# Prompt attention: value products before the next unit's scores, masks written into the empty score bank first, scales and the release of the result bank before the maxima

## The chip, the cores and the metric

One core of one Trainium2 chip runs the whole program. The metric is the time of one execution on the device, in microseconds (us). The profile is one further execution of the same program, recorded by the hardware profiler.

## The reference, cut to what matters

The program is one step of a hybrid decoder layer. Only the prompt's sparse attention is touched by the change: 1,024 prompt tokens, 8 query heads over 2 key/value groups, head size 64, and three branches per query, whose results are weighted by gates and added.

```
p_c = masked_softmax(q @ kc.T, pos_c <= pos_q);  o_c = p_c @ vc     # 63 compressed blocks
p_s = masked_softmax(q @ k_sel.T, causal);       o_s = p_s @ v_sel  # selected blocks
p_w = masked_softmax(q @ kw.T, last 512 keys);   o_w = p_w @ vw     # sliding window
return gates[..., 0:1] * o_c + gates[..., 1:2] * o_s + gates[..., 2:3] * o_w
```

With 1,024 tokens there are 16 blocks of 64 and 16 may be selected, so the selected branch is full causal attention.

## The kernel before, in words

`block_attend_prompt` works through 32 **units** (i, j): a tile of 128 queries (i, from 7 down to 0) and a pair of heads (j, one head of each key/value group g). The keys of a unit lie in two **segments**: segment 0 has the selected branch (i+1 tiles of 128 keys), segment 1 the window branch (up to five tiles) and the 63 compressed keys. A segment is cut into **pieces** of at most 512 columns for each g. For i of 4 and more each segment has two pieces: in segment 0 four tiles without a mask and then the remaining i-3 tiles, the last with the causal mask; in segment 1 four tiles with the edge mask and then one tile with the causal mask together with the compressed keys and their mask. For i of 2 and less each segment is one piece; for i = 3 the compressed keys are a piece of their own.

Each piece goes through four engines:

- TensorE, `score`: the products of queries and keys (line 1441, operand shape 64\*128) go into one of two score buffers `S` in PSUM, taken in turn. The masks are added as products with an identity in bf16 (line 1452, shape 128\*64). A piece n may be written when the exponentials of piece n-2 are done: `pe.wait_ge(exp_done, n - 1)`.
- VectorE, `maxima`: the row maxima of the piece (line 1543; line 1547 joins two pieces).
- ScalarE, `exps`: the exponentials into SBUF (line 1654). Those of a branch start when the maxima of all its pieces are there. `exp_done` counts pieces.
- TensorE, `turn`: transposes of the probabilities in groups of four tiles (line 1469, shape 128\*128); VectorE or ScalarE copies them out (line 1523); TensorE, `weigh`: the value products (line 1486, shape 128\*64) add up in the one PSUM bank `total_of`.

The scale of a unit (1 over the sum, times the gate) is made by VectorE (`scales`, lines 1559 to 1565), spread over 384 columns by GpSimd (line 1617), and transposed as the last entry of the unit's segment 1 (line 1463). `finish` (line 1573) multiplies a unit's results by it, and thereby frees `total_of`: the first value product of the next unit waits for `fin_done`.

Each engine runs its instructions in the written order. TensorE is one segment ahead with the scores: while it turns and weighs segment k of unit u it scores segment k of unit u+1. Its order, for each segment: the first group's transposes, the scores and masks of unit u+1, the value products of the group before, then the second group's transposes, and so on. In VectorE's order `finish` of the unit before stands behind `maxima`, and `scales` behind all of segment 0.

Of the kernel before, what the change touches and what calls it, by code (L numbers as in the profile page):

```python
# [23 lines left out]
P = 128  # L24
# [1298 lines left out]
def block_attend_prompt(nc, L, PS, C, k_gain, qT, kT, kcT, kv_cmp, R, gates, oaT):  # L1323
# [6 lines left out]
    with ctx:  # L1330
        sem = L.signals.named("a_")
        masks_ready, pad_zeroed, spread_ready, s_done, max_done, exp_done, sc_ready, tp_done, act_pt, dve_pt, pv_done, fin_done, o_done, dve_step, pool_step = map(
            sem, ("masks", "pad", "spread", "s", "max", "exp", "sc", "tp", "act_pt", "dve_pt", "pv", "fin", "o", "dve_step", "pool_step"))
# [9 lines left out]
        ident16, causal16, edge16 = (T2(f"a_{n}16", [P, P], BF16) for n in ("ident", "causal", "edge"))  # L1343
# [4 lines left out]
        S = [PS[8][:, 1024 * n:1024 * n + 1024].rearrange("p (g n) -> p g n", g=2) for n in range(2)]  # L1348
# [3 lines left out]
        def window(i):  # L1352
            return max(0, i - NWT)
# [13 lines left out]
        def width(part):  # L1367
            return part[3] * P if part[0] else NCP
# [27 lines left out]
        piece_base = [0]  # L1396
# [16 lines left out]
        @block.tensor  # L1413
        def _(pe):
            def score(u, k):
                i, j = units[u]
                seg = pieces(i)
                n = piece_base[u] + k * len(seg[0])
                masked = []
                for piece in seg[k]:  # L1420
                    s = S[n % 2]
                    if n >= 2:
                        pe.wait_ge(exp_done, n - 1)
                    masks = []
                    for part in piece:
                        branch, a, k0, tiles, col = part
                        w = width(part)
                        if branch == 0:
                            masks.append((col, NCP, cmpmask16[:, 64 * i:64 * i + NCP]))
                        else:  # L1430
                            if k0 + tiles == i + 1:
                                masks.append((col + w - P, P, causal16[:, :]))
                            if branch == 2 and k0 + NWT == i:
                                masks.append((col, P, edge16[:, :]))
                    for part in piece:
                        branch, a, k0, tiles, col = part
                        w = width(part)
                        for g in range(2):
                            rows = slice(64 * g, 64 * g + 64)
                            key = kT[rows, branch - 1, k0 * P:k0 * P + w] if branch else kcT[rows, 0, 0:NCP]  # L1440
                            ins = nc.tensor.matmul(s[:, g, col:col + w], qT[rows, j, i * P:(i + 1) * P], key, start=(part is piece[0]), stop=not masks)  # L1441
                    if masks:
                        masked.append((s, masks))
                    else:
                        assert not masked and len(piece) == 1
                        ins.then_inc(s_done, 1)
                    n += 1
                for s, masks in masked:
                    for g in range(2):
                        for m, (c, cols, mask) in enumerate(masks):  # L1450
                            for h in (slice(0, 64), slice(64, P)):
                                ins = nc.tensor.matmul(s[h, g, c:c + cols], ident16[:, h], mask, start=False, stop=(m == len(masks) - 1))  # L1452
                    ins.then_inc(s_done, 1)

            def turn(f):
                u, k, n, quad = stream[f]
                if f >= 3:
                    pe.wait_ge(act_pt if on_act[f - 3] else dve_pt, copied[f - 3])
                bank = TURN[f % 3]
                if quad is None:  # L1460
                    pe.wait_ge(spread_ready, u + 1)
                    for b in range(3):
                        ins = nc.tensor.transpose(bank[:, b * P:(b + 1) * P], spread[:, b * P:(b + 1) * P], C["ident"])
                else:
                    if k == 1:
                        pe.wait_ge(pad_zeroed, 1 + u % 2)
                    pe.wait_ge(exp_done, piece_base[u] + len(pieces(units[u][0])[0]) if k == 0 else piece_base[u + 1])
                    for x, (branch, g, at, keys, kt) in enumerate(quad):
                        ins = nc.tensor.transpose(bank[:, x * P:(x + 1) * P], Pb[u % 2][:, g, at:at + keys], C["ident"])  # L1469
                ins.then_inc(tp_done, 1)  # L1470

            def weigh(f):
                u, k, n, quad = stream[f]
                if quad is None:
                    return
                i, j = units[u]
                if k == 0 and n == 0 and u >= 1:
                    pe.wait_ge(fin_done, u)
                pe.wait_ge(act_pt if on_act[f] else dve_pt, copied[f])
                for x, (branch, g, at, keys, kt) in enumerate(quad):  # L1480
                    if branch == 0:
                        v, first, last = kv_cmp[:, 1, 64 * g:64 * g + 64], True, True
                    else:
                        c = (VS0, VW0)[branch - 1] + 64 * g
                        v, first, last = R[:, kt, c:c + 64], kt == (0, window(i))[branch - 1], kt == i
                    ins = nc.tensor.matmul(total_of[64 * g:64 * g + 64, branch * P:(branch + 1) * P], v,
                                           PT[real[f] % RING][:, x * P:(x + 1) * P], start=first, stop=last)
                ins.then_inc(pv_done, 1)

            pe.wait_ge(masks_ready, 4)  # L1490
            score(0, 0)
            pe.wait_ge(kc_ready, 1)
            nc.tensor.transpose(PS[4][:, 0:NCP], kv_cmp[0:NCP, 0, :], C["ident"][0:NCP, 0:NCP]).then_inc(kc_turned, 1)
            pe.wait_ge(kc_copied, 1)
            score(0, 1)
            turned = []
            for u in range(NU):
                for k in range(2):
                    for n, group in enumerate(groups(u, k)):
                        for f in group:  # L1500
                            turn(f)
                        if n == 0 and u + 1 < NU:
                            score(u + 1, k)
                        for f in turned:
                            weigh(f)
                        turned = group
            for f in turned:
                weigh(f)

        def copy_quad(engine, f):  # L1510
            u, k, n, quad = stream[f]
            engine.wait_ge(tp_done, f + 1)
            src = TURN[f % 3]
            done = act_pt if on_act[f] else dve_pt
            put = nc.scalar.copy if on_act[f] else nc.vector.tensor_copy
            if quad is None:
                if u >= 2:
                    engine.wait_ge(fin_done, u - 1)
                put(Bt[u % 2], src[:, 0:3 * P]).then_inc(done, 1)
                return  # L1520
            if real[f] >= RING:
                engine.wait_ge(pv_done, real[f] - RING + 1)
            put(PT[real[f] % RING][:, 0:len(quad) * P], src[:, 0:len(quad) * P]).then_inc(done, 1)
# [6 lines left out]
        def _(dve):  # L1530
# [36 lines left out]
            def finish(u):  # L1567
                f = last_of_unit[u]
                dve.wait_ge(pv_done, real[f + 1])
                dve.wait_ge(dve_pt, copied[f])  # L1570
                if u >= 2:
                    dve.wait_ge(o_done, u - 1)
                nc.vector.tensor_tensor(part_o[u % 2], total_of[:, 0:3 * P], Bt[u % 2], ALU.mult).then_inc(fin_done, 1)
# [23 lines left out]
            for u in range(NU):  # L1597
                for k in range(2):
                    for n, group in enumerate(groups(u, k)):
                        for f in group:  # L1600
                            if not on_act[f]:
                                copy_quad(dve, f)
                        if n == 0 and u + 1 < NU:
                            maxima(u + 1, k)
                        if n == 0 and k == 0 and u:
                            finish(u - 1)
                    if k == 0:
                        scales(u)
            finish(NU - 1)

        @block.gpsimd
# [1692 lines left out]
```

## Time and profile before

| | |
|---|---|
| median of 3 runs | 2288.47 us (2286.33 to 2289.51) |
| the profiled execution | 2286.91 us |
| its span (first to last instruction) | 2285.1 us |
| prompt attention in it | 698.67 to 996.62 us: 297.95 us |
| TensorE busy over the span | 2097.3 us (92%) |
| VectorE, ScalarE, GpSimd busy | 895.9, 521.0, 562.3 us |
| mean granted TensorE clock | 0.97 of full speed |

The profiled execution lies 1.8 us above its span and 1.56 us under the median. Instructions are listed by their line. "PEld" is TensorE's loading of weights, which may run beside its products. The end of a product is modelled, so a row's start is surer than its length; a fp32 product shows as two records, so "x8" is four products. Idle time in brackets names the instruction that ended it.

### The profile page before, as it was taken

The page shows a single profiled execution, that of the slowest core. Times are in us where ns is not written, and L with a number is a line of the kernel's source. Part 1 is how long each engine was busy: PE and PEld are TensorE (multiplying, and loading weights), DVE is VectorE, ACT ScalarE, POOL GpSimd, SP SyncE. Part 2 cuts the span into 40 slices and gives each one's busy share as a digit, 9 for nine tenths or more (in the row PEclk, how much of TensorE's full clock was granted, in tenths as well). Part 3 has the DMA queues.
Part 4 walks back from the last instruction along what each step waited for, and adds up shares of the span by engine and source line. Part 5 has one row for each costly group of instructions (what it writes and reads, how often), then busy time and mean ns, then how long its engine had stood idle before and what let it go on. Part 6 is the DMA issues. An engine that isn't in the chain of part 4 may idle for free. (4 is left out here: it accounts for less than half of the span.)

```text
span 2285.1 us, 46305 instructions
## 1 busy us (share of the span) xinstructions
PE 2097.3 (92%) x18884; PEld 1518.7 (66%) x18884; DVE 895.9 (39%) x2063; ACT 521.0 (23%) x1470; POOL 562.3 (25%) x643
## 2 busy tenths in 40 slices
PE   8999999899888999978987999999999999898976
PEld 6446664588775666646666888884568777667732
DVE  2015444355466766634553534332564111111111
ACT  2211111234334555533421111110111111111100
POOL 1027112122240111230023524442211222222222
PEclk9999999999989999999997999999989999999999
DMA  5001040000060000055546122114567999999997
GB/s 176 29 30 39 34 159 2 1 2 2 2 112 7 1 2 1 2 132 175 156 123 156 28 56 67 54 38 141 195 244 270 368 370 373 370 368 370 369 378 269
DMA packets 169601, 323.95 MB, mean 142 GB/s; under 512 B 34207, under 2 KB 102312, under 8 KB 169182
## 3 DMA queue, kind: packets, MB, share of 16 engines
q1 hardware_dynamic: 149270, 293.02, 36.9%
q0 software_dynamic: 12096, 21.43, 4.0%
q10 hardware_dynamic: 8016, 6.46, 0.9%
q8 instruction: 152, 2.49, 0.4%
q14 instruction: 67, 0.55, 0.1%
HBM read 302.03 MB, written 40.36 MB: 150 GB/s over the span
## 5 line engine op out<-in xcount | busy, mean ns | idle before, releaser
L428 PE MATMUL psum<-w,hT 128*128 128x512 f32 (+1 forms) x512 | 203.3, 555 | 0.0
L428 PE MATMUL psum<-hT,w 128*128 128x344 f32 x576 | 169.1, 454 | 0.0
L428 PEld LDWEIGHTS psum<-w,hT 128*128 128x128 f32 x512 | 97.7, 194 | 97.3 <-issue 89.8
L1654 ACT ACTIVATE a_P<-psum,a_nmax 128x512 f32<-128x512 f32 (+4 forms) x256 | 123.3, 496 | 135.5 <-DVE a_nmax L1547 85.5
L428 PEld LDWEIGHTS psum<-hT,w 128*128 128x128 f32 x576 | 108.6, 190 | 57.1 <-ACT dnT L479 0.9
L1543 DVE TENSOR_REDUCE a_nmax<-psum 128x2 f32<-128x1024 f32 (+4 forms) x128 | 90.3, 736 | 50.4 <-PE psum L1452 42.5
L2872 PE MATMUL psum<-f_wg,f_xT 128*32 128x384 f32 x864 | 97.4, 487 | 9.5 <-DMA f_wg<-w_gate 8.8
L2806 POOL DMA_INDIRECT f_x<-h_rows,tokens x36 | 37.8, 1050 | 276.5 <-PE psum L2857 168.9
L2872 PE MATMUL psum<-f_wu,f_xT 128*32 128x384 f32 x864 | 97.2, 487 | 4.9 <-DMA f_wu<-w_up 4.9
L2874 PE MATMUL psum<-f_wg,f_xT 128*32 128x128 f32 x864 | 98.5, 273 | 0.0
L2874 PE MATMUL psum<-f_wu,f_xT 128*32 128x128 f32 x864 | 98.3, 273 | 0.0
L2366 DVE TENSOR_TENSOR x_g<-psum,x_g 128x258 f32<-128x258 f32 x112 | 44.5, 424 | 126.5 <-PE psum L2299 126.1
L2874 PEld LDWEIGHTS psum<-f_wu,f_xT 128*32 128x32 f32 x864 | 93.6, 110 | 0.0
L2874 PEld LDWEIGHTS psum<-f_wg,f_xT 128*32 128x32 f32 x864 | 93.3, 110 | 0.0
L2816 POOL DMA_INDIRECT out_y_prompt<-f_out,tokens x34 | 48.7, 1431 | 173.2 <-ACT f_out L2994 101.3
L2299 PE MATMUL psum<-hT,x_wg 128*128 128x258 f32 x384 | 88.9, 381 | 1.5 <-PEq L166 1.3
L1469 PE MATMUL psum<-constants,a_P 128*128 128x128 f32 x592 | 86.4, 282 | 3.5 <-ACT a_P L1654 3.4
L1441 PE MATMUL psum<-kT,qT 64*128 64x512 f32 (+3 forms) x384 | 80.6, 520 | 8.5 <-ACT a_P L1654 5.3
L2983 ACT ACTIVATE f_sg<-psum 128x384 f32<-128x384 f32 (+1 forms) x34 | 15.0, 441 | 303.3 <-PE psum L2874 160.2
L2299 PEld LDWEIGHTS psum<-hT,x_wg 128*128 128x128 f32 x384 | 72.8, 190 | 12.7 <-issue 2.2
L1617 POOL COPY R<-a_scale 128x384 f32<-128x384 f32 x32 | 16.2, 505 | 249.6 <-DVE a_scale L1565 210.2
L1469 PEld LDWEIGHTS psum<-constants,a_P 128*128 128x128 f32 x592 | 63.0, 141 | 20.9 <-issue 19.2
(631 smaller groups left out, 4470.7 us busy)
## 6 DMA issues: line engine op xcount, KB each, us to landing
f_wg<-w_gate SPq DMA_DIRECT2D x64, 1024.0 KB, 21.3
f_wu<-w_up SPq DMA_DIRECT2D x64, 1024.0 KB, 22.0
f_wd<-w_down SPq DMA_DIRECT2D x64, 1024.0 KB, 21.6
k_stage<-cache_nsa SPq DMA_DIRECT2D x128, 192.0 KB, 2.5
w<-w_in SPq DMA_DIRECT2D x6, 2048.0 KB, 8.3
x_wg<-w_in SPq DMA_DIRECT2D x16, 512.0 KB, 4.8
x<-x_prompt SPq DMA_DIRECT2D x8, 512.0 KB, 6.1
o_w<-w_out SPq DMA_DIRECT2D x2, 2048.0 KB, 8.4
```

The source lines that it names most:

```text
L428: ins = nc.tensor.matmul(PS[i % 4][0:m_rows, 0:n], lhsT, rhs, start=(k == 0), stop=(k == KD - 1))
L1441: ins = nc.tensor.matmul(s[:, g, col:col + w], qT[rows, j, i * P:(i + 1) * P], key, start=(part is piece[0]), stop=not masks)
L1469: ins = nc.tensor.transpose(bank[:, x * P:(x + 1) * P], Pb[u % 2][:, g, at:at + keys], C["ident"])
L1543: ins = nc.vector.tensor_reduce(stats[:, c:c + 2], S[n % 2][:, :, col:col + width(part)], AX.X, ALU.max, negate=True)
L1617: nc.gpsimd.tensor_copy(spread.rearrange("p (c n) -> p c n", n=64), scale[:, u % 2, 0:6].unsqueeze(2).to_broadcast([P, 6, 64])).then_inc(s ...
L1654: ins = nc.scalar.activation(Pb[u % 2][:, g, o:o + w], S[n % 2][:, g, col:col + w], ACT.Exp, bias=nmax[:, u % 2, c0 + g:c0 + g + 1], accum ...
L2299: ins = nc.tensor.matmul(PS[i % 8][:, 0:CHUNK], a, b, start=(k == 0), stop=(k == last))
L2366: nc.vector.tensor_tensor(out[:, :], PS[i % 8][:, 0:CHUNK], x[:, :], ALU.add).then_inc(sum_done, 1)
L2806: pool.indirect_dma_start(out=x[b % 2][slots(b), :], out_offset=None, in_=h2_rows, in_offset=bass.IndirectOffsetOnAxis(ap=tokens[slots(b), ...
L2816: pool.indirect_dma_start(out=y, out_offset=bass.IndirectOffsetOnAxis(ap=tokens[slots(b), b, c:c + 1], axis=0), in_=out[b % 2][slots(b), : ...
L2872: nc.tensor.matmul(PS[bank][row[t], 0:NQ], xT[b % 2][:, k, row[t]], m[:, k, 0:NQ], start=(k == 0), stop=(k == KD - 1))
L2874: ins = nc.tensor.matmul(PS[bank][row[3], P * t:P * t + P], xT[b % 2][:, k, row[t]], m[:, k, NQ:FE], start=(k == 0 and t == 0), stop=(k == ...
```

## The change

Three parts. (1) On TensorE the value products of the group before now stand ahead of `score(u + 1, k)`, not behind it. (2) `score` first writes the masks of all pieces of the segment into the still empty score buffers and then the scores of all pieces on top; each piece's masks carry the piece's wait for its buffer. Within a piece the masks now go half by half of the partitions. The number of products is the same. (3) On VectorE `finish(u - 1)` and `scales(u)` stand ahead of `maxima(u + 1, 0)`.

```diff
-                for piece in seg[k]:
-                    s = S[n % 2]
-                    if n >= 2:
-                        pe.wait_ge(exp_done, n - 1)
+                for n, piece in enumerate(seg[k], base):
                     masks = []
...
+                    masked.append(masks)
+                    if masks:
+                        if n >= 2:
+                            pe.wait_ge(exp_done, n - 1)
+                        for g in range(2):
+                            for h in (slice(0, 64), slice(64, P)):
+                                for m, (c, cols, mask) in enumerate(masks):
+                                    nc.tensor.matmul(S[n % 2][h, g, c:c + cols], ident16[:, h], mask, start=(m == 0), stop=False, skip_group_check=True)
+                for n, piece in enumerate(seg[k], base):
+                    s, masks = S[n % 2], masked[n - base]
+                    if not masks and n >= 2:
+                        pe.wait_ge(exp_done, n - 1)
                     for part in piece:
...
-                            ins = nc.tensor.matmul(s[:, g, col:col + w], qT[rows, j, i * P:(i + 1) * P], key, start=(part is piece[0]), stop=not masks)
...
-                for s, masks in masked:
-                    for g in range(2):
-                        for m, (c, cols, mask) in enumerate(masks):
-                            for h in (slice(0, 64), slice(64, P)):
-                                ins = nc.tensor.matmul(s[h, g, c:c + cols], ident16[:, h], mask, start=False, stop=(m == len(masks) - 1))
+                            ins = nc.tensor.matmul(s[:, g, col:col + w], qT[rows, j, i * P:(i + 1) * P], key, start=(not masks and part is piece[0]), stop=True, skip_group_check=True)
                     ins.then_inc(s_done, 1)
...
+                        for f in turned:
+                            weigh(f)
                         if n == 0 and u + 1 < NU:
                             score(u + 1, k)
-                        for f in turned:
-                            weigh(f)
                         turned = group
...
+                        if n == 0 and k == 0:
+                            if u:
+                                finish(u - 1)
+                            scales(u)
                         if n == 0 and u + 1 < NU:
                             maxima(u + 1, k)
-                        if n == 0 and k == 0 and u:
-                            finish(u - 1)
-                    if k == 0:
-                        scales(u)
```

## Rows read from the trace of the kernel before

**Rows 1.** Windows: us, busy (count) of PE, PEld, DVE, ACT, POOL; clock, DMA, GB/s.

```profile
712.11:749.10 36.99, 35.69 (x361) 24.56 (x361) 25.85 (x49) 19.99 (x71) 3.26 (x7) 0.95 0.01 2
749.10:795.60 46.50, 43.83 (x476) 31.56 (x475) 34.14 (x68) 24.85 (x89) 5.50 (x12) 1.00 0.01 2
795.60:840.15 44.55, 41.76 (x452) 29.63 (x451) 31.82 (x65) 23.99 (x88) 5.52 (x12) 1.00 0.01 2
840.15:883.05 42.90, 39.73 (x427) 27.88 (x426) 29.62 (x64) 23.67 (x89) 5.51 (x12) 1.00 0.01 2
...
970.22:985.60 15.38, 12.10 (x151) 8.75 (x150) 8.04 (x24) 8.97 (x42) 4.12 (x9) 1.00 0.01 2
```

**Rows 2.** Waits in the attention stage: us in total, times, longest.

```profile
PE psum L1486 <- DVE R L1573: 10.2, 15, 1.0
PE psum L1441 <- ACT a_P L1654: 6.9, 8, 2.9
PE psum L1463 <- POOL R L1617: 6.1, 10, 1.1
```

**Rows 3.** Timeline of one loop at i = 6: start, length, instruction, idle before.

```profile
772.46 1.86 PE L1441 MATMUL psum<-kT,qT 64*128 64x512 f32 x8
...
773.64 2.09 DVE L1543 TENSOR_REDUCE a_nmax<-psum 128x2 f32<-128x1024 f32 x2 [0.38 <-PE psum L1441]
...
776.04 0.69 ACT L1654 ACTIVATE a_P<-psum,a_nmax 128x512 f32<-128x512 f32 x1 [2.21 <-DVE a_nmax L1547]
...
776.48 1.09 PE L1486 MATMUL psum<-a_PT,R 128*64 128x128 f32 x16 [0.68 <-DVE R L1573]
...
778.40 0.21 ACT L1654 ACTIVATION_READ_ACCUMULATOR a_P<-psum,a_nmax 128x1 f32 x1
...
778.53 1.35 PE L1441 MATMUL psum<-kT,qT 64*128 64x512 f32 x8
...
780.32 1.55 DVE L1543 TENSOR_REDUCE a_nmax<-psum 128x2 f32<-128x1024 f32 x2 [1.00 <-PE psum L1452]
...
782.19 0.69 ACT L1654 ACTIVATE a_P<-psum,a_nmax 128x512 f32<-128x512 f32 x1 [3.10 <-DVE a_nmax L1547]
...
783.44 0.20 ACT L1654 ACTIVATION_READ_ACCUMULATOR a_P<-psum,a_nmax 128x1 f32 x1
...
784.03 1.87 PE L1441 MATMUL psum<-kT,qT 64*128 64x512 f32 x8
...
784.70 0.23 ACT L1654 ACTIVATION_READ_ACCUMULATOR a_P<-psum,a_nmax 128x1 f32 x1
```

**Rows 4.** Timeline at i = 4: one segment 0.

```profile
872.36 1.13 PE L1441 MATMUL psum<-kT,qT 64*128 64x512 f32 x4
...
873.37 0.22 ACT L1654 ACTIVATION_READ_ACCUMULATOR a_P<-psum,a_nmax 128x1 f32 x1
...
873.65 0.49 PE L1441 MATMUL psum<-kT,qT 64*128 64x128 f32 x4 [0.16 <-ACT a_P L1654]
...
875.40 0.69 ACT L1654 ACTIVATE a_P<-psum,a_nmax 128x512 f32<-128x512 f32 x1 [1.33 <-DVE a_nmax L1547]
...
877.34 0.21 ACT L1654 ACTIVATION_READ_ACCUMULATOR a_P<-psum,a_nmax 128x1 f32 x1
```

**Rows 5.** Timeline, weight loads: from transposes to scores, and from masks to value products.

```profile
755.17 0.30 PEld L1441 LDWEIGHTS psum<-kT,qT 64*128 64x128 f32 x4 [0.17 <-issue]
...
756.84 0.12 PEld L1452 LDWEIGHTS psum<-a_cmpmask,a_ident 128*64 128x64 bf16 x2
...
756.90 0.20 PEld L1486 LDWEIGHTS psum<-R 128*64 128x64 f32 x4
```

**Rows 6.** Timeline at i = 1: from the end of the exponentials to the next scores.

```profile
965.88 0.21 ACT L1654 ACTIVATION_READ_ACCUMULATOR a_P<-psum,a_nmax 128x1 f32 x1
...
967.63 0.52 PE L1463 MATMUL psum<-constants,R 128*128 128x128 f32 x3 [0.54 <-POOL R L1617]
...
968.08 0.30 PEld L1441 LDWEIGHTS psum<-kT,qT 64*128 64x128 f32 x4 [0.17 <-issue]
```

More of the change, by code:

```diff
@@ L1417, in score @@
                 seg = pieces(i)
-                n = piece_base[u] + k * len(seg[0])
+                base = piece_base[u] + k * len(seg[0])
                 masked = []
-                for piece in seg[k]:
-                    s = S[n % 2]
-                    if n >= 2:
-                        pe.wait_ge(exp_done, n - 1)
+                for n, piece in enumerate(seg[k], base):
                     masks = []
-                    for part in piece:
-                        branch, a, k0, tiles, col = part
-                        w = width(part)
+                    for branch, a, k0, tiles, col in piece:
                         if branch == 0:
@@ L1431, in score @@
                             if k0 + tiles == i + 1:
-                                masks.append((col + w - P, P, causal16[:, :]))
+                                masks.append((col + (tiles - 1) * P, P, causal16[:, :]))
                             if branch == 2 and k0 + NWT == i:
                                 masks.append((col, P, edge16[:, :]))
+                    masked.append(masks)
[10 more added lines that the diff above has]
+                        pe.wait_ge(exp_done, n - 1)
                     for part in piece:
@@ L1440, in score @@
                             key = kT[rows, branch - 1, k0 * P:k0 * P + w] if branch else kcT[rows, 0, 0:NCP]
-                            ins = nc.tensor.matmul(s[:, g, col:col + w], qT[rows, j, i * P:(i + 1) * P], key, start=(part is piece[0]), stop=not masks)
[L1442 to L1447, printed above, removed]
-                for s, masks in masked:
-                    for g in range(2):
-                        for m, (c, cols, mask) in enumerate(masks):
-                            for h in (slice(0, 64), slice(64, P)):
-                                ins = nc.tensor.matmul(s[h, g, c:c + cols], ident16[:, h], mask, start=False, stop=(m == len(masks) - 1))
+                            ins = nc.tensor.matmul(s[:, g, col:col + w], qT[rows, j, i * P:(i + 1) * P], key, start=(not masks and part is piece[0]), stop=True, skip_group_check=True)
                     ins.then_inc(s_done, 1)
```

## The prediction

> **What bounds the kernel now.** I first read the windows [rows 1], cut at the first scores of i = 7, 6, 5, 4 and so on: the first covers three loops of a unit, the next three four loops each, the last three. What is to be seen is that TensorE is busy for 93 to 96% of them down to i = 4, and that the loop gets shorter by some 0.45 us for each tile of keys that falls away: 11.6, 11.1 and 10.7 us a unit at i = 6, 5 and 4. So the stage looks bound by TensorE. Next the waits [rows 2]: TensorE loses 10.2 us to `finish`, 6.9 us to score buffers that are still being read, and 6.1 us to the spread scales. These are what the change goes for, some 23 us if all of them went and nothing else moved.
>
> A busy share does not tell how near a second bound is. For this I read the timeline of one loop at i = 6 [rows 3] and followed the scores round. Scores of segment 0 start at 772.46, their maxima at 773.64, their exponentials at 776.04, the last of these ends at 778.61 (778.40 and 0.21). Scores of segment 1 start at 778.53, their maxima at 780.32, their exponentials at 782.19; the first piece's end at 783.64, the last at 784.93. The next unit's scores start at 784.03. The reader is to see that these start before the last exponential is over. They may, since the first piece of a segment goes into the buffer that was read first. TensorE's written order sets the loop of 11.57 us, with 0.68 us of waiting for `finish` in it; the chain of scores, maxima and exponentials overlaps with itself, and is only 0.39 us from being late at this point (783.64 against 784.03).
>
> **The change part by part.**
>
> *Masks first.* For i of 4 and more the second piece of every segment has a mask, and its masks now stand ahead of the first piece's scores. They wait for the second piece's buffer, which the last exponential of the segment before frees. So no score of a segment starts before all exponentials of the segment before have ended, and the overlap is gone. Queued behind this wait on TensorE are the scores, the next transposes and the value products; VectorE's maxima and ScalarE's exponentials wait for the scores. The chain closes on itself once for each segment. I add it up at i = 6, from the end E of the last exponential of one segment to that of the next.
>
> Segment 0: from E to the masks 0.05 (at i = 4 the last exponential ends at 873.59 and the scores that waited for it start at 873.65 [rows 4]); four masks and the turn to the scores 0.30 (below); from the first scores to the maxima 1.18; maxima of 1024 and 768 columns and the joining 2.40; exponentials 2.57 [rows 3]. Sum 6.50.
>
> Segment 1: 0.05 again; eight masks of the second piece and the turn 0.40 (the first piece's four have no reason to be late); scores to maxima 1.18, now as in segment 0, since the masks no longer stand behind; maxima 1.87; exponentials 2.74 [rows 3]. Sum 6.24.
>
> Together 12.74 us against 11.57 in this loop. TensorE's own work in it is 11.57 - 0.68 = 10.9 us, and fits beside this, so the chain sets the loop. At i = 4 the same links are 3.04 to the exponentials (872.36 to 875.40) and 2.15 for them (to 877.55) [rows 4], so segment 0 has 5.54 and the loop 11.78. That is 0.48 less for each tile; i = 5 lies between with 12.26, and i = 7 has 13.22. Against the windows [rows 1]:
>
> - i = 7: 3 x 13.22 = 39.7 against 36.99, +2.7
> - i = 6: 4 x 12.74 = 51.0 against 46.50, +4.5
> - i = 5: 4 x 12.26 = 49.0 against 44.55, +4.5
> - i = 4: 4 x 11.78 = 47.1 against 42.90, +4.2
>
> Sum +15.9 us for 15 loops.
>
> The turn from masks to scores is not in the trace. The nearest rows [rows 5]: two masks load in 0.12, side by side, so four in some 0.12 and eight in 0.23; from transposes to scores, another change of the operands' shape, the loads stop for 0.17; from masks to value products, where the shape stays 128\*64, they don't stop. I take 0.17, since masks to scores changes the shape: 0.30 and 0.40. Without a stop the loop is 0.35 shorter, -5 us over 15 loops; if the masks, which now go half by half, no longer load side by side, it is 0.35 longer, +5 us.
>
> The Trainium skill says on this, in TensorEngine Tiling (Array Packing), Key Properties, that a change of tiling mode drains TensorE while a change of tile within a mode does not. By that rule the turn costs a drain, as I took it, and 15.9 us stands; without the rule it would be 10.9 us. The rule also speaks against the change in one way: the number of mode changes in a segment stays three, but one of them now lies on the chain. The two loads in the rows agree with it.
>
> *Value products ahead of the scores.* Nothing is added. At i = 6 they keep TensorE busy for up to 0.8 us before the masks, which takes that much off the wait that one sees there, not off the loop, which the chain sets. They must not be late themselves: their copies were made a whole group before, as now.
>
> *`finish` and `scales` ahead of the maxima.* The wait of 0.68 in the loop goes: `finish` then needs only value products that end before the masks start. Its work and the three small operations of `scales` hide behind the 1.53 us (0.05 + 0.30 + 1.18) between E and the maxima; without this cover they would put about 0.6 us on the chain. For i of 4 and more the 0.68 saved is time that TensorE now spends at the masks. The sum has it already.
>
> *i = 3.* Only the compressed keys' piece, the second of segment 1, waits more; the wait for `finish` goes. I take 0, between -2 and +3 for four units.
>
> *i of 2 and less.* One piece to a segment, so no new wait for a buffer. The loop there runs over the spread scales: exponentials end at 966.09, the scales' transposes start at 967.63 after 0.54 of waiting, the next scores at 968.08 [rows 6]. Masks ahead of the scores put 0.40 in and take about 0.1 out behind. The value products of segment 0 now stand between the scales' transposes and the next scores: 4 to 12 records at 1.09 for 16 [rows 3], 0.25 to 0.8. Scales made earlier give back up to the 0.54. Net 0 to 0.75 a unit; I take 0.33, +4 us for 12 units, between 0 and +9. The start of the stage, where unit 0's second segment now waits for all of its first, I put at +0.4.
>
> **Sum.** 15.9 + 0 + 4 + 0.4 = +20.3 us on the profiled execution's 2286.9 gives 2307.2; the median lies 1.6 above that execution, so 2308.8, say 2309. The stage goes from 298 to 318 us. What follows it shifts and keeps its length.
>
> **Rivals.**
>
> *The masks never wait.* TensorE reaches them later by the value products: 784.03 plus about 0.8 is 784.8, and the last exponential ends at 784.93 [rows 3]. In this first round hardly anything is lost. Then all three waits of [rows 2] go, 23 us, and 2266 results. For it speaks that first round; against it, that the scores then start 1.1 us later than before, and with them their maxima, exponentials and the next E. It decides if the loop from E to E is under TensorE's 10.9 us, 1.8 less than the rows add up to.
>
> *Lost and won are equal.* The chain is shorter than I think by about 1.1 us a loop (the exponentials' last sums not waited for, the turns free), and the loop stays where it was: 2289. Against it: each link is a row without a wait in it.
>
> *The clock falls too.* TensorE now stands up to 1.5 us at a time, and is busy for 10.9 of 12.74 us, 85%. At i = 0 it is busy for 12.10 of 15.38 us, 79%, at a granted clock of 1.00, which is 2.4 GHz [rows 1]; so it should hold. If it fell to 1.2 GHz, 10.9 us of work would be 21.8, some 9 us more for each unit; two units make it 2327.
>
> **How the numbers follow.** Forecast 0.83, masks never wait 0.07, equal 0.05, clock 0.05. Time: 2309. Range: the lower ends (turn -5, i = 3 -2, small i -4) give 2298, the upper ends (+5, +3, +5) 2322; they hardly meet, so 2297 to 2320. What a measurement of this kernel can tell from no change is about 0.2%, 4.6 us. Faster 0.07, same 0.05, slower 0.88 (forecast and clock).
>
> **What the profile would show.** Right: at i = 6 each mask group is the instruction that waits for ScalarE, twice a unit, 0.4 to 1.2 us each; first scores start some 0.3 us after the last exponential has ended, in every segment down to i = 4; loops of 12.7 us there; no more wait for `finish`; windows for i = 7 to 4 about 187 us together in place of 171; loops at i of 2 and less longer by a few tenths. Wrong: masks that start without a wait and loops under 11 us (the first rival); a turn of under 0.2 us between masks and scores (lower end); a granted clock of 0.5 in a stretch of the stage (the last). The prediction as a whole fails if some link, above all the 1.18 us from scores to maxima, gets much shorter than in the rows.

## The result and the profile after

The changed kernel takes 2300.84 us in the median of 6 runs (2298.83 to 2302.72), the kernel before 2287.67 (2285.43 to 2289.51) beside it: a ratio of 1.0058 (1.0045 to 1.0071), 13.2 us slower where 2309 had been forecast. The profiled execution took 2302.72 us with a span of 2301.0. Prompt attention runs from 698.47 to 1010.67 us, 312.20 in place of 297.95; of the 15.8 us between the two profiled executions it holds 14.25.

In the changed kernel the masks are L1437 and the scores L1448, and the lines behind them have numbers 4 lower than before: transposes of probabilities L1465, spread transposes L1459, value products L1482, maxima L1539, `finish` L1569, exponentials L1650.

The windows of the changed kernel, cut at the first masks of each i (columns as in [rows 1]):

```profile
713.79:752.77 38.98, 35.38 (x369) 25.36 (x370) 27.22 (x52) 19.44 (x67) 3.26 (x7) 1.00 0.01 2
752.77:803.05 50.28, 45.47 (x476) 32.45 (x476) 34.42 (x69) 25.07 (x89) 5.50 (x12) 1.00 0.01 1
803.05:851.40 48.35, 43.07 (x450) 30.59 (x450) 32.10 (x66) 24.20 (x89) 5.50 (x12) 1.00 0.01 2
851.40:896.91 45.51, 40.39 (x427) 28.89 (x428) 29.11 (x63) 22.43 (x83) 5.50 (x12) 1.00 0.01 1
...
982.55:998.25 15.70, 11.96 (x149) 9.17 (x147) 8.16 (x24) 9.09 (x43) 4.13 (x9) 1.00 0.01 2
998.25:1010.67 12.42, 8.45 (x68) 5.83 (x64) 4.86 (x14) 5.19 (x24) 3.65 (x8) 0.73 0.01 1
```

Against [rows 1] the first four (i = 7 to 4) are 2.0, 3.8, 3.8 and 2.6 us longer, 12.2 together, and TensorE is busy for 89 to 91% of them. The three windows from i = 3 to 1, not shown, are 1.5 us shorter together, that of i = 0 is 0.3 longer; the start of the stage is 1.9 and its end 1.4 longer (the last row, where the clock is the first thing to see: 0.73).

TensorE's waits in the attention stage:

```profile
PE psum L1437 <- ACT a_P L1650: 26.8, 38, 3.0
PE psum L1465 <- ACT a_P L1650: 7.3, 11, 0.9
...
PE psum L1459 <- POOL R L1613: 2.1, 4, 0.6
```

The 10.2 us of `finish` [rows 2] are gone and the spread scales fell from 6.1 to 2.1: the change does what it says. In their place the masks stand and wait for the exponentials, 26.8 us in 38 waits.

The timeline of one loop at i = 6 (start, length, instruction, idle before):

```profile
777.63 0.23 ACT L1650 ACTIVATION_READ_ACCUMULATOR a_P<-psum,a_nmax 128x1 f32 x1
...
777.91 0.14 PEld L1437 LDWEIGHTS psum<-a_causal,a_ident 128*64 128x64 bf16 x4 [1.01 <-ACT a_P L1650]
777.91 0.30 PE L1437 MATMUL psum<-a_causal,a_ident 128*64 128x128 bf16 x4 [0.77 <-ACT a_P L1650]
...
778.14 0.30 PEld L1448 LDWEIGHTS psum<-kT,qT 64*128 64x128 f32 x4
...
779.32 2.09 DVE L1539 TENSOR_REDUCE a_nmax<-psum 128x2 f32<-128x1024 f32 x2 [0.84 <-PE psum L1448]
...
781.72 0.69 ACT L1650 ACTIVATE a_P<-psum,a_nmax 128x512 f32<-128x512 f32 x1 [3.38 <-DVE a_nmax L1543]
...
784.08 0.21 ACT L1650 ACTIVATION_READ_ACCUMULATOR a_P<-psum,a_nmax 128x1 f32 x1
...
784.35 0.25 PE L1437 MATMUL psum<-a_causal,a_ident 128*64 128x128 bf16 x2 [0.51 <-ACT a_P L1650]
...
784.64 1.35 PE L1448 MATMUL psum<-kT,qT 64*128 64x512 f32 x8
...
785.82 1.56 DVE L1539 TENSOR_REDUCE a_nmax<-psum 128x2 f32<-128x1024 f32 x2 [2.17 <-PE psum L1448]
...
787.69 0.69 ACT L1650 ACTIVATE a_P<-psum,a_nmax 128x512 f32<-128x512 f32 x1 [2.92 <-DVE a_nmax L1543]
...
790.20 0.23 ACT L1650 ACTIVATION_READ_ACCUMULATOR a_P<-psum,a_nmax 128x1 f32 x1
...
790.48 0.30 PE L1437 MATMUL psum<-a_causal,a_ident 128*64 128x128 bf16 x4 [0.77 <-ACT a_P L1650]
```

This is the same round as [rows 3], and every link now begins where the one before ends. The last exponential ends at 777.86, masks start at 777.91, scores at 778.14, maxima 1.18 later, exponentials after 2.40, and the last of these ends 2.57 later at 784.29; then 0.06, eight masks and the turn in 0.29, 1.18, 1.87, 2.74. From mask to mask it is 12.57 us, and twice in each loop TensorE has nothing to do (0.77 and 0.51 us in these rows).

### The profile page after: what moved, and what is told of

Read it like the earlier page. It is cut to its first block and busy times, and to the rows that moved or that the text cites. A ratio compares the mean times of both kernels' runs of the same rounds, so it can differ in the third digit from the quotient of the medians.

```text
span 2301.0 us, 46305 instructions
## 1 busy us (share of the span) xinstructions
PE 2101.4 (91%) x18884; PEld 1526.9 (66%) x18884; DVE 896.9 (39%) x2063; ACT 521.5 (23%) x1470; POOL 562.3 (24%) x643
## 5 line engine op out<-in xcount | busy, mean ns | idle before, releaser
L1650 ACT ACTIVATE a_P<-psum,a_nmax 128x512 f32<-128x512 f32 (+4 forms) x256 | 123.0, 494 | 149.4 <-DVE a_nmax L1543 102.1
L1539 DVE TENSOR_REDUCE a_nmax<-psum 128x2 f32<-128x1024 f32 (+4 forms) x128 | 90.2, 736 | 72.4 <-PE psum L1448 72.0
L1465 PE MATMUL psum<-constants,a_P 128*128 128x128 f32 x592 | 88.4, 285 | 7.3 <-ACT a_P L1650 7.3
L1465 PEld LDWEIGHTS psum<-constants,a_P 128*128 128x128 f32 x592 | 64.0, 142 | 30.4 <-issue 24.3
L1448 PE MATMUL psum<-kT,qT 64*128 64x512 f32 (+3 forms) x384 | 77.0, 507 | 0.0
```

What stands on the lines that cost most here:

```text
L1539: ins = nc.vector.tensor_reduce(stats[:, c:c + 2], S[n % 2][:, :, col:col + width(part)], AX.X, ALU.max, negate=True)
L1650: ins = nc.scalar.activation(Pb[u % 2][:, g, o:o + w], S[n % 2][:, g, col:col + w], ACT.Exp, bias=nmax[:, u % 2, c0 + g:c0 + g + 1], accum ...
```

## The experiments

The times of e1 to e4 stand against 2284.52 us for the kernel before on the same chip, those of e5 to e8 against 2284.31, of e9 to e11 against 2285.11. "Loop" is the time from one unit's scores of the compressed keys to the next unit's at i = 6; before it was 11.57, in the changed kernel 12.57.

**Parts (1) and (3) without the masks (e1).** `score` as before, the rest as changed.

```diff
-                    masked.append(masks)
-                    if masks:
-                        if n >= 2:
-                            pe.wait_ge(exp_done, n - 1)
...
+                for s, masks in masked:
+                    for g in range(2):
...
+                                ins = nc.tensor.matmul(s[h, g, c:c + cols], ident16[:, h], mask, start=False, stop=(m == len(masks) - 1))
```

(against the changed kernel)

> Value products ahead and scales and release ahead as in the changed kernel, scores and masks in the order of before. Theory A (the wait of the second piece's masks ahead of the first piece's scores closes the chain of scores, maxima and exponentials): the loop at i = 6 is TensorE's own work again, 10.9 to 11.0 us, against 12.57 after and 11.57 before; no wait for the release; 2277 us (2273 to 2282), under the kernel before. Rival B (the moved value products or the moved scales make the loop longer): the loop stays at 12 us and more, 2295 us and more.

2279.43 us, 0.9979 (0.9969 to 0.9990): faster than both kernels. The loop is 11.27. One of them, in the timeline:

```profile
771.56 0.23 ACT L1654 ACTIVATION_READ_ACCUMULATOR a_P<-psum,a_nmax 128x1 f32 x1
...
771.82 0.16 DVE L1559 TENSOR_TENSOR a_total<-a_total 128x4 f32<-128x4 f32 x1 [0.18 <-ACT a_P L1654]
...
772.32 2.08 DVE L1543 TENSOR_REDUCE a_nmax<-psum 128x2 f32<-128x1024 f32 x2
...
774.52 1.02 DVE L1523 COPY R<-psum 128x512 f32<-128x512 f32 x2
...
774.72 0.69 ACT L1654 ACTIVATE a_P<-psum,a_nmax 128x512 f32<-128x512 f32 x1 [2.46 <-DVE a_nmax L1547]
...
777.08 0.21 ACT L1654 ACTIVATION_READ_ACCUMULATOR a_P<-psum,a_nmax 128x1 f32 x1
...
778.45 1.22 DVE L1543 TENSOR_REDUCE a_nmax<-psum 128x2 f32<-128x1024 f32 x1 [1.80 <-PE psum L1452]
```

The loss is in the masks, as the forecast has it, and the other two parts together gain. The loop is 0.3 longer than I expected, and the rows say why: the three operations of `scales` need the last exponential (771.79) and stand ahead of the maxima, which start 0.53 after it. In the changed kernel the masks and scores hid them. The chain here is 0.53, 2.40, 2.57, then 0.05 and 1.11 to the maxima of segment 1, 1.87 and 2.74: 11.27, the loop itself.

**Each part alone (e2, e3, e4).** Against the kernel before, e2 has only `score` changed, which is the diff above read the other way round; e3 and e4 have these lines:

```diff
-                        if n == 0 and u + 1 < NU:
-                            score(u + 1, k)
                         for f in turned:
                             weigh(f)
+                        if n == 0 and u + 1 < NU:
+                            score(u + 1, k)
```

```diff
+                        if n == 0 and k == 0:
+                            if u:
+                                finish(u - 1)
+                            scales(u)
                         if n == 0 and u + 1 < NU:
                             maxima(u + 1, k)
-                        if n == 0 and k == 0 and u:
-                            finish(u - 1)
-                    if k == 0:
-                        scales(u)
```

> Only the masks go first; value products, scales and release in the order of before. Theory A: the chain alone sets the loop, 12.5 to 12.7 us at i = 6, with waits for the release of up to 1 us hidden in it; 2300 us (2296 to 2305). Rival B: the loop is that of before, 11.6 us, 2286 to 2290 us.

> Only the value products go ahead of the scores; masks, maxima, release and scales as before. The scores, and behind them the maxima and the release, come some 0.6 us later, so that the next value products wait longer for the release: 1.3 us in place of 0.7. Theory A: loop at i = 6 of 12.1 us (11.8 to 12.4), no wait at masks, 2296 us (2291 to 2300). Rival B': the value products fill the wait for the exponentials and nothing else moves, 2284 to 2288 us.

> Only scales and release go ahead of the maxima; TensorE's order as before. The release waits for value products that stand behind the next scores, so the maxima start some 2.4 us later than now. Theory A (the chain through the maxima counts): loop at i = 6 of 13 us (12.6 to 13.6), 2310 us (2303 to 2318). Rival B'': VectorE has time, and the wait for the release of 0.7 us goes, 2277 to 2284 us.

All three lose: 2308.56 (1.0102, 1.0083 to 1.0120), 2310.21 (1.0111, 1.0093 to 1.0129) and 2311.70 us (1.0118, 1.0098 to 1.0138). e4 came out as expected; e2 and e3 lost 9 and 14 us more. The loops are 12.56, 12.44 and 13.21. For e2 that is the chain; but at i = 4 its loops are 12.01 and not the changed kernel's 11.61, and the stretch from i = 3 to the middle of i = 0 is 5.2 us longer than before (95.40 against 90.21). What the other parts remove is there again: all of the wait for `finish` below lies at i of 4 and more, and in the later stretch TensorE waits 6.1 us for the spread scales, where it waits 4.2 in the kernel before and 0.6 in the changed one. I didn't follow that stretch link by link, so it is not shown that these waits are the whole of the 9 us. The wait for `finish` in e2, in e3, and, the other way round, in e4:

```profile
PE psum L1482 <- DVE R L1569: 13.7, 15, 1.2
```

```profile
PE psum L1486 <- DVE R L1573: 21.8, 19, 1.5
```

```profile
DVE R L1573 <- PE psum L1486: 44.5, 30, 2.1
```

In e4 `finish` stands ahead of the maxima, but the value products it needs stand behind the next scores and their masks. The timeline of e4:

```profile
767.00 1.77 PE L1441 MATMUL psum<-kT,qT 64*128 64x512 f32 x8
...
768.71 0.30 PE L1452 MATMUL psum<-a_causal,a_ident 128*64 128x128 bf16 x4
...
769.06 0.39 PE L1486 MATMUL psum<-a_PT,kv_cmp 128*64 128x128 f32 x4
...
769.50 0.56 DVE L1573 TENSOR_TENSOR R<-psum,R 128x384 f32<-128x384 f32 x1 [1.70 <-PE psum L1486]
...
770.47 2.08 DVE L1543 TENSOR_REDUCE a_nmax<-psum 128x2 f32<-128x1024 f32 x2
```

The scores start at 767.00; 1.18 later, as in [rows 3], would be 768.18 for the maxima, which start at 770.47. In e3 it is the mirror image: the value products stand ahead of the scores, but wait for a `finish` that stands behind the maxima, and the scores wait with them. In e3 the stretch from i = 3 to the middle of i = 0 is longer too, 99.90 us against 90.21. The profiled execution of e3 took 2317.03 us, 6.8 more than its median, and 6 of these stand in its last two loops, 15.95 us in place of 9.99, so they don't explain the median. The windows there:

```profile
985.00:1000.00 15.00, 10.96 (x124) 7.95 (x123) 7.35 (x21) 8.92 (x40) 3.58 (x8) 1.00 0.01 2
1000.00:1009.00 9.00, 7.84 (x54) 5.02 (x52) 3.12 (x9) 2.94 (x14) 1.90 (x5) 0.51 0.00 0
```

Parts (1) and (3) are one change: each moves its work past the other's. (1) puts the accumulators' last products early enough for an early `finish`, (3) frees the accumulators in time for early products.

**Masks first in one segment only (e5, e6).** On top of e1; e6 has `k == 1`.

```diff
+            def score(u, k):
+                (score_masks_first if k == 0 else score_scores_first)(u, k)
```

> The values ahead and the scales and the release ahead as in the changed kernel; masks first only in segment 0, segment 1 with scores and then masks as before. Chain theory: from the last exponential of segment 1 to the maxima of the next segment 0 lie a wait of 0.05, masks with the turn 0.23 and scores 1.18, together 1.46, where the kernel with scores first has 0.53 (the three steps of the scales): 0.93 more in each of the 15 loops with i from 4 on, a loop of 12.20 us at i=6, so 2279.4 + 14 = 2293 us (2290 to 2296). Rival, that what costs is the number of turns of TensorE between masks and the other shapes and not the place in the chain: half of the 21 us between the two kernels, 2290 us, with loops of 11.9. Rival, that both segments share one price that is paid once: 2300.

> As the run with masks first in segment 0, but masks first only in segment 1, segment 0 with scores and then masks. Chain theory: from the last exponential of segment 0 to the maxima of segment 1 lie 0.05, masks 0.29 and scores 1.18, together 1.53, where the kernel with scores first has 1.16: 0.37 more in each of 15 loops, a loop of 11.64 us at i=6 and 2279.4 + 5.5 = 2285 us (2282 to 2288). Rival of turns: 2290, loops of 11.9. Rival of one price paid once: 2300. The two prices of the chain theory add up to the 1.30 between the loops of 12.57 and 11.27.

2293.03 us (1.0042, 1.0028 to 1.0055) and 2285.47 (1.0003, 0.9991 to 1.0015), with the windows of one loop of e5 and of e6:

```profile
772.05:784.26 12.21, 11.40 (x122) 7.90 (x120) 8.53 (x17) 6.26 (x22) 1.37 (x3) 1.00 0.01 1
```

```profile
767.87:779.51 11.64, 11.13 (x122) 7.94 (x119) 8.45 (x18) 6.27 (x22) 1.38 (x3) 1.00 0.01 1
```

Forecast were loops of 12.20 and 11.64, and 2293 and 2285 us. The prices add up: 0.93 and 0.37 make the 1.30 between 11.27 and 12.57. A price for each turn, or one paid once, would have given equal loops or two of 12.57. What a masks-first segment costs is what it adds to its own link of the chain.

**Masks by piece (e7).** All of the change, but each piece's masks ahead of its own scores.

```diff
-                    masked.append(masks)
+                    if n >= 2:
+                        pe.wait_ge(exp_done, n - 1)
                     if masks:
-                        if n >= 2:
-                            pe.wait_ge(exp_done, n - 1)
                         for g in range(2):
...
-                for n, piece in enumerate(seg[k], base):
-                    s, masks = S[n % 2], masked[n - base]
-                    if not masks and n >= 2:
-                        pe.wait_ge(exp_done, n - 1)
+                    s = S[n % 2]
                     for part in piece:
```

> The changed kernel, but the masks of each piece just ahead of that piece's own scores, not all masks of a segment ahead of its first scores. Chain theory: the scores of the first piece need no exponential of the segment just ended, so they are done by then, and its maxima run while the masks and scores of the second piece follow; the chain is then no longer than with scores first (loops of 11.27 at i=6 or less) and what is left is TensorE's own work with up to three more turns of 0.1 to 0.23 each: loops of 11.3 to 11.8, 2280 to 2287 us, middle 2283. Rival, that masks ahead of scores cost by themselves wherever they stand: as the changed kernel, 2298 to 2302.

2278.27 us, 0.9972 (0.9959 to 0.9986). Loops are 11.40, 10.75 and 10.27 at i = 6, 5 and 4, and the time lies 2 us under the expected range. The timeline of segment 1 (masks L1435, scores L1443, maxima L1534):

```profile
766.04 1.13 PE L1443 MATMUL psum<-kT,qT 64*128 64x512 f32 x4
...
767.10 0.25 PE L1435 MATMUL psum<-a_causal,a_ident 128*64 128x128 bf16 x2
...
767.22 1.55 DVE L1534 TENSOR_REDUCE a_nmax<-psum 128x2 f32<-128x1024 f32 x2 [1.29 <-PE psum L1443]
...
767.40 0.49 PE L1443 MATMUL psum<-kT,qT 64*128 64x128 f32 x4
```

The first piece's scores start before the last exponential (766.28) is over; its maxima start at 767.22, 0.94 after that exponential where the changed kernel has 1.53, and before the second piece has scores. The changed kernel loses because all masks of a segment go first, not because masks go before scores.

**Scales behind the maxima (e8), and behind the copies too (e9).** e1, for i of 4 and more with `finish(u - 1)` ahead of the maxima, and `scales(u)` right behind them (e8, below) or behind the loop over the groups, at the end of segment 0 (e9). `late` is i of 4 and more.

```diff
                         if n == 0 and k == 0:
                             if u:
                                 finish(u - 1)
-                            scales(u)
+                            if not late:
+                                scales(u)
                         if n == 0 and u + 1 < NU:
                             maxima(u + 1, k)
+                        if n == 0 and k == 0 and late:
+                            scales(u)
```

> The kernel with scores first, values ahead and release ahead (2279.4), but for i from 4 on the scales stand behind the first maxima again; the release stays ahead of them. Chain theory: its loop of 11.27 at i=6 is one chain: last exponential, scales 0.53, maxima to exponentials 2.40, exponentials 2.57, 0.05 and 1.11 to the maxima of segment 1, 1.87 to its exponentials, 2.74. With the scales out of it the second maxima wait for masks that are done 1.18 after the last exponential, and the exponentials start 2.54 after it, not 2.93: 0.39 less, 10.9 at i=6. TensorE has about 0.2 us of such a loop to give (transposes that wait 0.16 for a copy, 0.02 at the scores), so 0.15 to 0.39 over 15 loops, 2274 to 2277 us, middle 2276. Rival, that TensorE's own work is the bound of that loop already: 2279 to 2280, with the same 11.27.

2278.43 us, 0.9980 (0.9967 to 0.9992): not told apart from e1 in time, and the forecast of the loop was wrong: 11.59, not 10.9 to 11.1. The timeline of e8 shows what took the place of the scales:

```profile
772.60 2.09 DVE L1543 TENSOR_REDUCE a_nmax<-psum 128x2 f32<-128x1024 f32 x2 [0.50 <-PE psum L1441]
...
774.81 0.16 DVE L1559 TENSOR_TENSOR a_total<-a_total 128x4 f32<-128x4 f32 x1
...
775.31 1.01 DVE L1523 COPY R<-psum 128x512 f32<-128x512 f32 x2
...
776.05 0.66 PE L1469 MATMUL psum<-constants,a_P 128*128 128x128 f32 x4 [0.19 <-DVE R L1523]
```

The maxima start 0.35 after the last exponential (772.25), 0.18 sooner than in e1. But the scales then push back the copies, 3.06 behind it in place of 2.73, and TensorE's transposes wait for these. At i = 5 and 4, with shorter maxima, the loops did fall, to 10.53 and 10.12 from e1's 10.61 and 10.29.

> As the run with the scales behind the first maxima (scores first, values and release ahead), but for i from 4 on the scales stand behind the copies of segment 0 too, where the kernel before has them. Reading to test: in that run the loop at i=6 grew to 11.58 because the scales (0.50) lay between the maxima and the copies for which TensorE's transposes wait. If so, the maxima start 0.35 after the last exponential and not 0.53, the copies follow them at once, and the loop at i=6 falls below 11.27, to 11.1 (11.05 to 11.2): 2276 to 2278 us. Rival, that the maxima ahead of the scales are themselves what hurts: 11.5 or more again, 2278 or more. Rival, that the loop of 11.27 was TensorE's own: 11.27, 2279.

2277.71 us, 0.9962 (0.9948 to 0.9976). The timeline of e9, and the window of its loop:

```profile
773.22 2.09 DVE L1543 TENSOR_REDUCE a_nmax<-psum 128x2 f32<-128x1024 f32 x2 [0.50 <-PE psum L1441]
...
775.42 1.02 DVE L1523 COPY R<-psum 128x512 f32<-128x512 f32 x2
...
775.82 1.09 PE L1469 MATMUL psum<-constants,a_P 128*128 128x128 f32 x8
```

```profile
767.65:778.84 11.19, 11.19 (x122) 7.83 (x120) 8.44 (x17) 6.25 (x22) 1.37 (x3) 1.00 0.01 1
```

The copies follow the maxima, the transposes don't wait, and the loop falls to 11.19. As in e8 VectorE waits 0.50 for the scores, and no product of TensorE in this loop shows a wait, which points to TensorE's own order as the bound. The busy share alone would not tell: e1's loop is as full, 11.27 of 11.27 us.

**Masks by piece with late scales (e10), and the best of both (e11).** e10 is e7 with e9's scales. e11 has e9's order for i of 4 and more, and e7's for i up to 3.

> Masks by piece as in that run (2278.3; loops 11.40 at i=6, 10.75 at i=5, 10.27 at i=4), with the scales of i from 4 on behind the copies of segment 0. Reading to test: that loop is TensorE's own work, with the turns added, and not the chain over the vector engine; then taking 0.3 out of that chain leaves 11.40 at i=6, 2277 to 2279 us. Rival, that the chain is its bound too: 11.1 at i=6, 2273 to 2275.

> A version put together from the runs: values and release ahead everywhere; for i from 4 on scores first and the scales behind the copies of segment 0; for i up to 3 masks by piece and the scales ahead. From the kernel with scores first, its 15 loops give back 0.1 to 0.2 each (2) and i up to 3 takes 98.3 in place of 100.3 (2): 2275 us (2272 to 2278). Rival, that the time at i up to 3 depends on the clock in the last loops and not on the order of the masks: 2277 to 2279.

e10: 2278.63 us, 0.9973 (0.9963 to 0.9983); e11: 2277.53 us, 0.9958 (0.9943 to 0.9973). The window of a loop of e10:

```profile
762.46:773.87 11.41, 11.41 (x122) 7.85 (x120) 8.45 (x18) 6.26 (x22) 1.38 (x3) 1.00 0.01 1
```

e10's loop stays at e7's 11.40 with the scales out of VectorE's way: it is TensorE's own work. Against e9 it has three more turns between masks and scores and one fewer from value products to scores, and costs 0.21 more. e11 keeps e9's loop (11.19) and e7's shorter stretch at small i: from i = 3 to the middle of i = 0 it takes 87.88 us where e9 takes 89.06, both at a clock of 1.00, so this part is the order and not the clock. By time alone the two explanations of its expectation aren't told apart. It has the lowest median of all and beats both kernels, the changed one by 1% by the two ratios; from e9 and e1 it isn't told apart by time.

## Why the prediction was right, and where it was off

The forecast held: slower, inside the range, 8 us under its middle. The stage was to grow by 20.3 us and grew by 14.25; the other 2 us lie outside the stage and between the profiled executions and the medians. The terms below were forecast too high by 2.6 (the turn), 0.9 (i = 4) and 5.2 (i of 3 and less), and too low by 1.5 and 1.4 (start and end); that the last two take back a part of the others is luck. By its steps:

*The chain sets the loop.* Right. The forecast's links of 0.05, 1.18, 2.40, 2.57, 1.87 and 2.74 all stand in the rows after to 0.01. That the chain is what sets the time, e5 and e6 show, whose loops came out to 0.01 from sums of links, and e7, which takes the wait off the first piece and has its loop back.

*The turn from masks to scores.* A mis-sized term, taken as 0.30 and 0.40, measured 0.23 (777.91 to 778.14) and 0.29 (784.35 to 784.64). Four masks load in 0.14, still side by side, and the scores' load starts 0.09 later (777.91 and 0.14 to 778.14). I had taken the 0.17 that [rows 5] show from transposes to scores. A nearer pair stands between these rows, the turn from scores to masks:

```profile
756.25 0.31 PEld L1441 LDWEIGHTS psum<-kcT,qT 64*128 64x128 f32 x4
...
756.62 0.14 PEld L1452 LDWEIGHTS psum<-a_edge,a_ident 128*64 128x64 bf16 x4
```

There the loads stop for 0.06. The loop is 12.57 and not 12.74, 2.6 us less over 15 loops. The rule that I had weighed, of the Trainium skill (TensorEngine Tiling (Array Packing), Key Properties), that a change of tiling mode drains TensorE, gives no size. In this trace there is a stop of about half of what I took.

*i = 4.* Forecast +4.2, measured +2.6. The last of its four loops ends with the first scores of i = 3, whose first segment waits for nothing; that loop is 10.68 us, not 11.61. With the turn this makes 15.9 - 2.6 - 0.9 = 12.4, and 12.2 was measured.

*i = 3 and less.* The largest miss: forecast 0 and +4, measured -0.5 and -0.7. From the start of the masks to the maxima it is 1.19 us at i = 1, where scores and masks had taken 1.21: the masks ahead cost nothing, since as many fall away behind. The scales give back 0.4 a unit (1.14 from the last exponential to the spread transposes in place of 1.54 [rows 6]), and the value products in the loop take that up.

*Start and end.* Forecast +0.4 and nothing, measured +1.9 and +1.4. At the start it is the forecast's own mechanism, priced too low. The scores of unit 0's second segment, in the kernel before and in the changed one:

```profile
705.63 2.47 PE L1441 MATMUL psum<-kT,qT 64*128 64x512 f32 x8 [2.89 <-ACT a_P L1654]
```

```profile
707.09 2.51 PE L1448 MATMUL psum<-kT,qT 64*128 64x512 f32 x8
```

Before, they start 1.19 ahead of the end of the first segment's last exponential (706.82); in the changed kernel 0.52 behind it (706.57), and the maxima come 2.65 behind it in place of 2.00. The next unit loses its head start as well: its masks start 0.05 behind the end of the exponentials (713.74), where its scores had started 1.24 ahead of it (712.11 against 713.35). The two make 0.65 and 1.29, and the forecast had named the first alone. The clock is low here in both kernels, and as low:

```profile
705.63:708.35 2.72, 2.72 (x12) 1.60 (x12) 0.00 (x0) 1.20 (x4) 0.00 (x0) 0.51 0.00 0
```

```profile
707.09:709.85 2.76, 2.76 (x17) 1.62 (x13) 0.63 (x1) 0.00 (x0) 0.00 (x0) 0.50 0.00 0
```

At the end it is the clock. The changed kernel has 1.00 up to 1002 us and 0.52, about 1.2 GHz, in the 4 us after it. e7 has the same order there at a clock of 1.00, and from the last unit's masks to the end of the stage (978.66 to 989.67) it takes 11.01 us, where the changed kernel takes 12.42 and the kernel before 11.02. It isn't a mark of this change: over the last two loops the clock was 1.00 in e2, e4, e7 and e10 and 0.50 in e3. So the rival of the clock came true in one short stretch of the profiled execution, at a price of 1.4 us and not 18.

*The wait that goes.* Right that `finish` is not waited for and that `scales` hide behind masks and scores; e1 shows the price without this cover, 0.53 where 0.6 had been put.

*What I had not seen.* Parts (1) and (3) were costed as things that free TensorE for a wait. Without the masks they shorten the loop by 0.3 us, and each of them alone costs 26 and 27 us. The rival of 2266 needed a loop under 10.9 us; the best order tried has 11.19, with no wait of TensorE in it.

## What to carry to other kernels

Before instructions are gathered into a group, ask which of them waits longest: the group starts when that one may. Here one mask's buffer held back scores that could have started before the last exponential, and the same masks cost 0.1 to 0.2 us a loop where each stands by its own piece (11.40 in e7 against 11.27 and 11.19), too little to be seen in the time. Two moves on two engines that release each other are judged together, since either alone can have the opposite sign (e1 against e3 and e4). A loop whose engine is 94% busy can be a few tenths from a second bound, so add up the chain from the rows, link by link, before a wait is put into it.

## What the runs showed that I had not expected

The order of products costs TensorE little: three more turns between masks and scores, with one fewer from value products to scores, are 0.21 us a loop (11.40 against 11.19). A few small operations of VectorE, 0.50 us, made the loop longer behind the maxima (11.59) than ahead of them (11.27), and shortest behind the copies (11.19), so that their place was worth 0.4 us a loop. And the clock can fall to 1.2 GHz in the last microseconds of a stage: in the profiled execution of e3 it was 0.51 and 0.50 from 1000 to 1020 us, after a stretch at 1.00 in which TensorE was busy for 10.96 of 15.00 us; the kernel before has 12.10 of 15.38 in the like place [rows 1] and stayed at 1.00. What tells the two apart is open.
